# Layer 1's last sum of expert rows: one chunk of 128 rows by TensorE, ScalarE and two half stores

## The diff under test

Chunk 1's two adds leave VectorE. TensorE, after its expert loop, runs sixteen products whose result nobody reads, waits for the residual and chunk 1's loads, and for each half of 512 columns adds the three operands in PSUM by three products with the identity. ScalarE copies each half into `tokbuf`, and SyncE stores each half by itself. Sample and chunk 0 stay as they were. `idle_products(16, 4)` issues 16 products of 128x128 by 128x288 into PSUM bank 4.

```diff
@@ SyncE
-            for c in range(CH):
-                sp.wait_ge(S["y_sum"], c + 2)
-                sp.dma_start(o["yp"]...[:, c, :], tokbuf[:, c, :]).then_inc(S["y_out"], 16)
-            sp.wait_ge(S["y_out"], 16 * NT)
+            sp.wait_ge(S["y_sum"], CH)
+            sp.dma_start(yp[:, 0, :], tokbuf[:, 0, :]).then_inc(S["y_out"], 16)
+            for half in range(2):
+                w = slice(half * HALF, (half + 1) * HALF)
+                sp.wait_ge(S["xr_sb"], 2 * KT + half + 1)
+                sp.dma_start(yp[:, BACK_ORDER[CH], w], tokbuf[:, BACK_ORDER[CH], w]).then_inc(S["y_out"], 16)
+            sp.wait_ge(S["y_out"], 16 * (NT + 1))
@@ ScalarE, after experts(1)
+            for half in range(2):
+                act.wait_ge(S["yt"], NT + half + 1)
+                act.copy(tokbuf[:, BACK_ORDER[CH], half * HALF:(half + 1) * HALF], PS[:, half, :]).then_inc(S["xr_sb"], 1)
@@ VectorE
-            for c in BACK_ORDER:
+            for c in BACK_ORDER[0:CH]:
                 m = tok[c][1]
                 dve.wait_ge(s_yb[c], 4 * 16)
...
@@ TensorE, after experts(1)
+            idle_products(16, 4)
+            c = BACK_ORDER[CH]
+            pe.wait_ge(S["xrows_sb"], 4 * NT)
+            pe.wait_ge(s_yb[c], 4 * 16)
+            for half in range(2):
+                w = slice(half * HALF, (half + 1) * HALF)
+                for i, rows in enumerate((tokbuf[:, c, w], y_second[:, c, w], x_rows[c][:, w])):
+                    mm = pe.matmul(PS[:, half, :], ident, rows, start=(i == 0), stop=(i == 2))
+                mm.then_inc(S["yt"], 1)
```

More of the change, by code:

```diff
@@ L625, in _ @@
             sp.dma_start(o["ys"].rearrange("b t d -> (b t) d"), tokbuf[0:TSA, CH, :]).then_inc(S["y_out"], 16)
-            for c in range(CH):
-                sp.wait_ge(S["y_sum"], c + 2)
-                sp.dma_start(o["yp"].rearrange("a (c p) d -> p (a c) d", p=P)[:, c, :], tokbuf[:, c, :]).then_inc(S["y_out"], 16)
-            sp.wait_ge(S["y_out"], 16 * NT)
+            yp = o["yp"].rearrange("a (c p) d -> p (a c) d", p=P)
+            sp.wait_ge(S["y_sum"], CH)
[5 more added lines that the diff above has]
+            sp.wait_ge(S["y_out"], 16 * (NT + 1))
             sp.wait_ge(S["rows_out"], 80)
```

## The computation

```python
for i in range(DEPTH):
    ...
    hp = hp + mp
    hs = hs + ms
    hp = hp + hier_moe(rms_norm(hp, norm2[i]), ...)   # top-1 group, top-2 experts
    hs = hs + hier_moe(rms_norm(hs, norm2[i]), ...)
return (hp, hs, ...)
```

## Where the time went without the edit

| | us |
|---|---|
| median of 3 runs (lowest, highest) | 656.22 (655.57, 661.52) |
| the profiled execution, its own time | 657.39 |
| its span in the profile | 655.6 |
| TensorE busy | 599.0 (91%) |
| VectorE busy | 282.3 (43%) |
| ScalarE busy | 144.9 (22%) |
| ScalarE copy of 128x512 from PSUM (L834), mean of one | 0.586 |

### Its profile

How to read it: one execution, slowest core, us unless ns; L and a number is a source line. 1 busy time by engine, 2 the same in 40 slices (tenths; PEclk the granted TensorE clock), 3 DMA queues, 4 the chain that set the end, 5 groups by cost and what they waited for, 6 DMA issues and landing times.

```text
span 655.6 us, 11369 instructions
## 1 busy us (share of the span) xinstructions
PE 599.0 (91%) x4118; PEld 406.1 (62%) x4118; DVE 282.3 (43%) x860; ACT 144.9 (22%) x325; POOL 117.5 (18%) x175
## 2 busy tenths in 40 slices
PE   9999999998999998599999999887999799999860
PEld 7777787755555555476666776566776555555420
DVE  3121321055644433625776677550104555434224
ACT  4211110170111111312111454421006211111100
POOL 0000000001333332005222222230000123332210
PEclk9999999998999999799999999999999899999985
DMA  8989009455899991999324676789998769999635
GB/s 311 352 284 354 11 7 410 169 205 213 344 411 406 411 404 75 331 387 385 111 90 128 209 257 224 250 287 377 412 409 294 275 246 407 409 411 411 237 136 217
DMA packets 64133, 184.61 MB, mean 282 GB/s; under 512 B 12382, under 2 KB 13072, under 8 KB 60366
## 3 DMA queue, kind: packets, MB, share of 16 engines
q1 hardware_dynamic: 52334, 153.17, 61.9%
q0 software_dynamic: 10400, 26.00, 11.2%
q10 hardware_dynamic: 1344, 4.72, 1.8%
HBM read 178.45 MB, written 13.50 MB: 293 GB/s over the span
## 4 chain that ended last, share of the span: by engine, by line
PE 76%; DMA 9%; DVE 7%; issue 4%; ACT 2%; POOL 1%; ACTq 0%; POOLq 0%; DVEq 0%
PE PS L1473 29%; PE PS L1602 13%; PE PS L1622 8%; DMA zT<-h_rows,where 6%; PE PS L1812 4%; PE PS L1584 2%; PE PS L1459 2%; PE PS L1829 2%; DMA zT<-y_rows 2%; PE PS L1871 2%; DMA y_rows<-zT,where 1%; PE PS L1802 1%; PE PS L1710 1%; PE PS L1796 1%; PE PS L1612 1%
## 5 line engine op out<-in xcount | busy, mean ns | idle before, releaser
L1473 PE MATMUL PS<-hT,half_b 128*128 128x288 f32 x384 | 97.6, 409 | 0.0
L1473 PEld LDWEIGHTS PS<-hT,half_b 128*128 128x128 f32 x384 | 71.8, 191 | 21.3 <-DVE zT L1319 1.4
L658 POOL DMA_INDIRECT zT<-h_rows,where x33 | 34.2, 1036 | 225.8 <-PE PS L1584 127.4
L1473 PE MATMUL PS<-hT,half_a 128*128 128x288 f32 x256 | 66.4, 412 | 0.0
L663 POOL DMA_INDIRECT y_rows<-zT,where x33 | 33.5, 1015 | 145.0 <-ACT zT L834 140.3
L1473 PEld LDWEIGHTS PS<-hT,half_a 128*128 128x128 f32 x256 | 47.3, 190 | 16.8 <-DVE zT L1319 2.8
L1602 PE MATMUL PS<-ew_in,zT 128*64 128x256 f32 x416 | 50.5, 398 | 3.0 <-DVE zT L1156 1.5
L1170 DVE COPY zT<-PS 128x128 f32<-128x128 f32 x33 | 9.6, 292 | 94.4 <-PE PS L1612 89.9
L1602 PEld LDWEIGHTS PS<-ew_in,zT 128*64 128x64 f32 x416 | 32.5, 144 | 22.6 <-issue 10.4
L1098 DVE TENSOR_SCALAR zT<-lanes,slots 128x128 bf16<-128x128 bf16 x222 | 39.2, 248 | 1.8 <-DVE slots L1203 1.3
L834 ACT COPY zT<-PS 128x512 f32<-128x512 f32 x33 | 19.3, 586 | 91.5 <-PE PS L1622 91.5
(11 more groups left out here) (332 smaller groups left out, 924.1 us busy)
## 6 DMA issues: line engine op xcount, KB each, us to landing
ew_in<-in_moe_w_gate SPq DMA_DIRECT2D x13, 1024.0 KB, 13.6
ew_in<-in_moe_w_up SPq DMA_DIRECT2D x13, 1024.0 KB, 16.2
ew_down<-in_moe_w_down SPq DMA_DIRECT2D x13, 1024.0 KB, 16.1
half_b<-in_moe_w_gate SPq DMA_DIRECT2D x6, 1024.0 KB, 11.6
half_b<-in_moe_w_up SPq DMA_DIRECT2D x6, 1024.0 KB, 13.8
half_b<-in_moe_w_down SPq DMA_DIRECT2D x6, 1024.0 KB, 8.5
half_a<-in_moe_w_gate SPq DMA_DIRECT2D x6, 1024.0 KB, 12.1
half_a<-in_moe_w_up SPq DMA_DIRECT2D x6, 1024.0 KB, 13.7
```

The costliest lines, as they stand in the source:

```text
L658: pool.indirect_dma_start(out=x_slots[:, u, :], out_offset=None, in_=h_dram.rearrange("t (h n) -> (t h) n", h=2), in_offset=bass.IndirectO ...
L1473: mm = pe.matmul(PS[:, bank, 0:T], w[:, k, col:col + P], src[:, k, :], start=(k == 0), stop=(k == KT - 1))
```

## Measured

New time over old: 1.0069, so slower.

The changed kernel takes 661.46 us (median of 20 runs, 658.15 to 670.32), the kernel before 657.48 in the same comparison (20 runs). The ratio is 1.0069 (95% interval 1.0049 to 1.0089), about 4.5 us more; the medians themselves lie 4.0 us apart. The run of 670.32 us was slow as a whole, over 1.5% above the fastest of its kernel, and is not in the ratio. A second series of runs of both kernels gave 1.0084 (1.0055 to 1.0114).

A forecast was written before the change was run, and what follows sets the result against it. Bound by its tail: products wait for chunk 1 (about 649.8 us); 3.4 at half clock and 3.7 at full end near 656.9; copy 0.59, hand-overs 0.1 and store reach 660.3, 4.7 later than before. Predicted 660.7 us, range 658.3 to 664.0.

The forecast's parts named there:

- no loss over 1%: Whole kernel: time within 1% of the kernel before, chance 0.77; faster by over 1% 0.03, slower by over 1% 0.20.
- What bounds the tail: After the expert loop: chunk 1 lands just before VectorE comes to it; products can't begin before that, about 649.8 us.
- The price of a product: TensorE's six fp32 products in the tail: 0.9 us each at full clock, 1.7 at about half; six take 5.4 at full.
- The clock: TensorE before chunk 1's products: idle products end near 646.4 us, over 3 us early, so the clock falls.
- The mis-sized term: Chunk 1's products on TensorE: first two at half clock, 3.4 us, then four at full clock, 3.7 us.
- Copy and store: After the last product: ScalarE copy 0.59 us, hand-overs 0.1, half-size store 2.6 to landing or a little less.
- The sum: Tail to span's end: products end near 656.9 us, the store near 660.3, 4.7 us later than before.
- The way to no loss: Tail: chunk 1 lands near 647.6 us, clock stays full, half store takes 2.2 us, giving about 656.4.

## Review

### Why the prediction was right

The prediction was 660.7 us, with no loss over 1% as the likeliest case; the measured time is 661.46. The main cause, outright: the sum of the last chunk waits for loads that land about 8.3 us after the first is issued (645.21 against 636.90), so whatever is put in the place of VectorE's two adds (2.48 us) lies fully on the path to the end. Six fp32 products with the identity took 8.0 us there. With the adds back on VectorE, and the idle products and half stores kept, the stretch from the loads' issue to the end went back from 19.5 to 13.8 us (14.0 in the kernel before).

Point by point:

- *What bounds the tail.* The prediction took the landing of chunk 1 as the earliest start of the products. It was: TensorE stood idle 4.21 us until those loads had landed, and began 0.07 us before VectorE finished chunk 0. In the kernel before, chunk 1 landed at 650.0 and VectorE was free for it at 650.1, so freeing VectorE freed nothing.
- *The price of a product.* Forecast 0.9 us at full and 1.7 at half clock, 5.4 for six at full; measured starts 0.86 and 1.7 apart, and 5.4 us for all six when twenty-two idle products instead of sixteen kept the clock full. The prices are right, though the rows that they were read from give, by plain division of 1.94 and 3.24 us over four pairs of records, 0.97 and 1.6. The Trainium skill, "FP8 and Floating Point Precision", section "TensorE Precision Notes", says that true fp32 takes four passes through the array. An estimate from it, four times 512 columns, if a column takes one tick of 2.4 GHz, is 0.853 us; the trace agrees with 0.86.
- *The clock.* The prediction said that sixteen idle products end too early and that the clock falls before the landing. It did: the granted clock averaged 0.70 from 643 to 645 and stood at 0.50 when the products began. The mis-sized term is how long it stays there: forecast two products and 3.4 us, a count for which the prediction showed no row; measured three products and 5.25 us (645.35 to 650.6). The products took 8.0 us instead of 7.1. The Trainium skill, "TensorE: Matmul & The Clock Gate", section "What's actually happening", says that the throttled state is the default and that activity releases it; the trace agrees in kind, with 0.50 after 4.21 us of idleness and 1.00 throughout when the gap was 0.87 us.
- *What the clock is worth.* Twenty-two idle products instead of sixteen, with nothing else changed, gave 16.9 us from the loads' issue to the end instead of 19.5: 2.6 of the 5.5 us lost in the tail are the clock, the other 2.9 are what remains at full clock (longer products, a copy, less a shorter store). No idle products at all gave 19.0 and 19.7 us, sixteen 19.5 and 19.4: sixteen were as good as none.
- *Copy and store.* Forecast 0.69 for copy and hand-overs and 2.7 from there to the end; measured 0.6 (653.36 to 653.96) and 2.4 (to 656.4). The last store, of half the size, was about 0.6 us shorter to the end than the 3.05 of before. That is all that the halves gave; the first half's copy and store ran beside the second half's products, and the second half alone set the end.
- *The sum.* Forecast 4.7 us more in the profile's span; 660.7 is 4.5 more than the median of 656.22 that was known. The tail grew by 5.5 us (14.0 to 19.5) in the trace, the time by 0.69% (0.49 to 0.89), or 3.2 to 5.9 us. The errors partly cancel: from the landing to the end the forecast has 10.5 us and the trace 11.05, with the products 0.9 us longer and copy and store together 0.35 shorter than forecast. The other 0.3 us is the landing, put at 649.8 where work on chunk 1 began at 650.07. That the time came within 0.8 us of 660.7 is in part luck: the trace alone would give some 5.5 us more than the kernel before.
- *The way to no loss*, chunk 1 landing together with chunk 0 and a clock that stays full, did not come about: chunk 1's loads lay behind chunk 0's in the same queues and landed about 2.4 us later (TensorE could start at 645.35, VectorE with chunk 0 at 642.9). The terms named for this way (647.6, six products at full clock, copy and a store of 2.2) add up to 655.9 and not 656.4.

Leaving two of the three products of each half out shortened the tail by 4.1 us, to 15.35, and took the loss of time away (ratio 0.9991, 0.9965 to 1.0016), so it is the products' length and not the mere way over PSUM and ScalarE that costs.

What stays open: times and tails agree only to some 0.3%. The kernel with the adds back on VectorE had a ratio of 1.0031 (0.9995 to 1.0068) although its traced tail was no longer than before, so a cost of the rest of the change of up to 0.7% ahead of the tail is not excluded by the times; its one trace shows none in the last pass of the loop. The tail was traced twice in the changed kernel and in the kernel without idle products, and once in each of the others. Part of what varies ahead of the tail is TensorE's clock in the last pass of the loop: without idle products that pass took 25.4 us in one execution and 22.5 in another, and against the changed kernel's 22.8 the surplus of 2.6 us lies in two groups of products that ran at a lower clock.

### What to carry to other kernels

Work that can start only when the last load has landed is judged by its own latency: an engine that is busy is not a bottleneck there if it reaches the data as they land, and a free engine helps only if it is quicker. An fp32 add by products with the identity costs a full fp32 product for each operand (0.86 us for 512 columns at full clock here), against 1.23 us for a VectorE add of 1024 columns: for three operands of 1024 columns 5.4 us against 2.48. Idle products that are to keep the clock have to reach close to the landing: those that ended 0.87 us before TensorE's next work kept it, those that ended 4.21 us before were worth no more than none, and nothing between was tried. Count them from the trace, from the last real work to the landing.

### What the runs showed of the hardware

The half clock lasted longer into steady work than the prediction had assumed (3.4 us), and differently each time: about 5.25 us in the changed kernel, 5.0 in its repetition, 4.4 and 5.7 in the two runs without idle products, each from the first product to the rise that the mean granted clock of the windows gives (in the changed kernel 0.70 over 650 to 651 puts it near 650.6).

The clock showed in the last pass of the expert loop too. The same 32 products of it took 3.67 us after TensorE had been idle for 1.28 to 1.39 us (three traces), 5.29 to 5.36 us after 2.62 to 2.90 us (four traces), and 6.25 us after 4.26 us (one trace).

A single profile can hide a change of this size: the two spans differ by 0.8 us where 20 runs of each differ by about 4. In two traces of the changed kernel whose loads were issued at 636.9 and 642.1, the stretch from there to the end was 19.5 and 19.4 us.
